# Three one-pass products in the expert down projection, x transposed one block further ahead, and the scatter-add in two halves

## The diff under test

- The down projection becomes three products of fp32r parts. ScalarE makes the high part of the down weights (two pieces of 1024 columns for each expert) and of the transposed hidden rows, VectorE the low parts.
- The transposes of x move from the head of the body (block b+2) to behind the transposes of the hidden rows, and are for block b+3; the copies of x and its gather move one block ahead with them.
- ScalarE and VectorE keep expert numbers that an earlier body of the same four has loaded, and load one new number in a body.
- The scatter-add of a block becomes two indirect DMAs of 512 columns with a semaphore each; each waits for its own half of the block before and for its own copy out of PSUM. The tables of row numbers for it are made once.
- In the bodies of ScalarE and VectorE one piece of the gate and up weights stands ahead of the copies, and three pieces and the pieces of the down weights stand behind them.

```diff
+        half_all = slot_mem[:, 1024:1024 + 2 * (MAXBLK + 8)].bitcast(I32)
...
+        hs_b = [bias_t[:, 3072:3072 + F], gate_row[:, 0:F]]
+        hsT_hi = parts("hsT_hi", 36992, 2 * F)
+        hsT_lo = nc.alloc_sbuf_tensor_at("hsT_lo", [P, 2 * F], F32R, offset=gate_at + 4 * F)[:, :]
+        dn_lo = parts("dn_lo", NGU * GU, NDN * DN)
+        dn_hi = parts("dn_hi", 32768, 2 * DN)
...
+        def expert_at(eng, known, b, u, ahead):
+            if u == 0 and ahead == min(known["ahead"]):
+                known["at"] = {}
+            if u + ahead not in known["at"]:
+                known["at"][u + ahead] = expert_of(eng, b + ahead)
+            return known["at"][u + ahead]
...
             pe.wait_ge(s["hs_ready"], b + 2)
-            pe.wait_ge(s["hsT_ev"], b + 1)
+            pe.wait_ge(s["hsT_lo_ready"], b + 1)
             for k in range(KF):
-                mm = pe.transpose(ps[7][:, P * k:P * k + P], hs2[par][:, P * k:P * k + P], ident)
+                mm = pe.transpose(ps[7][:, P * k:P * k + P], hs_b[par][:, P * k:P * k + P], ident)
             mm.then_inc(s["hsT_done"], 1)
         def down(pe, b, par, e):
-            pe.wait_ge(s["dn_here"], e + 1)
-            pe.wait_ge(s["hsT_ev"], b + 2)
+            pe.wait_ge(s["dn_lo_ready"], DN_PIECES * e + DN_PIECES)
+            pe.wait_ge(s["hsT_lo_ready"], b + 2)
             pe.wait_ge(s["y_evA"], b + 1)
             pe.wait_ge(s["y_evD"], b + 1)
             for n in range(2):
                 for k in range(KF):
-                    mm = pe.matmul(ps[4 + n][:, :], hsT2[par][:, P * k:P * k + P], dn_cols(e, k, n), start=(k == 0), stop=(k == KF - 1))
+                    cols = slice(F * par + P * k, F * par + P * k + P)
+                    hi, lo = dn_cols(dn_hi, 2, e, k, n), dn_cols(dn_lo, NDN, e, k, n)
+                    for i, (hp, wp) in enumerate(((hsT_hi, hi), (hsT_hi, lo), (hsT_lo, hi))):
+                        mm = pe.matmul(ps[4 + n][:, :], hp[:, cols], wp, start=(k == 0 and i == 0), stop=(k == KF - 1 and i == 2))
             mm.then_inc(s["y_done"], 1)
...
+        def dn_split_hi(act, b, e, pieces):
+            act.wait_ge(s["dn_here"], e + 1)
+            for j in pieces:
+                act.activation(dn_hi[:, bass.ds((e % 2) * DN + j * DN_PIECE, DN_PIECE)], raw_dn[:, bass.ds((e % NDN) * DN + j * DN_PIECE, DN_PIECE)],
+                               ACT.Copy).then_inc(s["dn_hi_ready"], 1)
+        def dn_split_lo(dve, b, e, pieces):
+            for j in pieces:
+                dve.wait_ge(s["dn_hi_ready"], DN_PIECES * e + (1 + j))
+                dve.tensor_tensor(dn_lo[:, bass.ds((e % NDN) * DN + j * DN_PIECE, DN_PIECE)], raw_dn[:, bass.ds((e % NDN) * DN + j * DN_PIECE, DN_PIECE)],
+                                  dn_hi[:, bass.ds((e % 2) * DN + j * DN_PIECE, DN_PIECE)], ALU.subtract).then_inc(s["dn_lo_ready"], 1)
...
         def copy_hT(act, b, par):
             act.wait_ge(s["hsT_done"], b + 2)
-            act.activation(hsT2[par], ps[7][:, 0:F], ACT.Copy).then_inc(s["hsT_ev"], 1)
+            if not (isinstance(b, int) and b < 2):
+                act.wait_ge(s["y_done"], b - 1)
+            act.activation(hsT_hi[:, F * par:F * par + F], ps[7][:, 0:F], ACT.Copy).then_inc(s["hsT_hi_ready"], 1)
...
+        def copy_hT_lo(dve, b, par):
+            dve.wait_ge(s["hsT_hi_ready"], b + 1)
+            dve.tensor_tensor(hsT_lo[:, F * par:F * par + F], ps[7][:, 0:F], hsT_hi[:, F * par:F * par + F], ALU.subtract).then_inc(s["hsT_lo_ready"], 1)
...
+            gather(pool, 4, 0, last_token)
             def body(b, u):
-                named, returns = idx_s[:, u % 2:u % 2 + 1], pool.to_reg(b + 1)
-                gather(pool, b + 4, u, last_token)
+                named, returns = idx_s[:, 2 * (u % 2):2 * (u % 2) + 2], pool.to_reg(b + 1)
+                gather(pool, b + 5, (u + 1) % 4, last_token)
                 copied, before = pool.to_reg(b + 2), pool.to_reg(16 * b)
                 pool.wait_ge(s["acc_first"], 16 * NT // 2)
-                pool.wait_ge(s["acc_out"], 16 * NT // 2)
-                pool.wait_ge(s["to_ready"], returns)
-                if not (isinstance(b, int) and b == 0):
-                    pool.wait_ge(s["y_out"], before)
-                pool.wait_ge(s["y_evA"], copied)
-                pool.wait_ge(s["y_evD"], copied)
-                pool.indirect_dma_start(out, bass.IndirectOffsetOnAxis(ap=named, axis=0),
-                                        y_sb[u % 2], None, bounds_check=last_token, oob_is_err=False, compute_op=ALU.add
-                                        ).then_inc(s["y_out"], 16)
+                for n, (copy, done) in enumerate((("y_evA", "y_outA"), ("y_evD", "y_outD"))):
+                    pool.wait_ge(s["acc_out"], 16 * NT // 2)
+                    if n == 0:
+                        pool.wait_ge(s["to_ready"], returns)
+                    if not (isinstance(b, int) and b == 0):
+                        pool.wait_ge(s[done], before)
+                    pool.wait_ge(s[copy], copied)
+                    pool.indirect_dma_start(out_half, bass.IndirectOffsetOnAxis(ap=named[:, n:n + 1], axis=0),
+                                            y_sb[u % 2][:, 512 * n:512 * n + 512], None, bounds_check=last_half, oob_is_err=False, compute_op=ALU.add
+                                            ).then_inc(s[done], 16)
             all_blocks(pool, nblk, body)
...
             turn_h(pe, 0, 0)
+            turn_x(pe, 2, 2)
             gate_up(pe, 1, 1, expert_of(pe, 1))
             def body(b, u):
-                turn_x(pe, b + 2, (u + 2) % 4)
                 down(pe, b, u % 2, expert_of(pe, b))
                 turn_h(pe, b + 1, (u + 1) % 2)
+                turn_x(pe, b + 3, (u + 3) % 4)
                 gate_up(pe, b + 2, u % 2, expert_of(pe, b + 2))
             all_blocks(pe, nblk, body)
...
             silu_act(act, 0, 0)
+            act.wait_ge(s["tok_w_out"], 16)
+            first_block(act, 0, 0, None, dn_split_hi, range(DN_PIECES))
             copy_hT(act, 0, 0)
+            first_block(act, 1, e1, 0, dn_split_hi, range(DN_PIECES))
+            copy_xT_act(act, 2, 0)
             first_block(act, 2, expert_of(act, 2), e1, split_hi, range(PIECES))
+            act_known = {"ahead": (1, 2, 3), "at": {}}
             def body(b, u):
                 silu_act(act, b + 1, (u + 1) % 2)
-                e, e_before = expert_of(act, b + 3), expert_of(act, b + 2)
-                copy_xT_act(act, b + 2, u % 2)
-                first_block(act, b + 3, e, e_before, split_hi, (0, 1))
+                e_last, e_before, e = (expert_at(act, act_known, b, u, ahead) for ahead in act_known["ahead"])
+                first_block(act, b + 3, e, e_before, split_hi, (0,))
                 act.wait_ge(s["y_done"], b + 1)
                 if not (isinstance(b, int) and b < 2):
-                    act.wait_ge(s["y_out"], 16 * b - 16)
+                    act.wait_ge(s["y_outA"], 16 * b - 16)
                 act.activation(y_sb[u % 2][:, 0:512], ps[4][:, :], ACT.Copy).then_inc(s["y_evA"], 1)
                 copy_hT(act, b + 1, (u + 1) % 2)
-                first_block(act, b + 3, e, e_before, split_hi, (2, 3))
+                copy_xT_act(act, b + 3, (u + 1) % 2)
+                first_block(act, b + 3, e, e_before, split_hi, (1, 2, 3))
+                first_block(act, b + 2, e_before, e_last, dn_split_hi, range(DN_PIECES))
             all_blocks(act, nblk, body)
...
+                pairs = half_all.rearrange("p (b n) -> p b n", n=2)
+                for n in range(2):
+                    step(dve.tensor_scalar(pairs[:, :, n], idx_all, 2.0, float(n), ALU.mult, ALU.add))
...
+            dve.sem_inc(s["hsT_lo_ready"], 1)
             dve.sem_inc(s["y_evD"], 1)
             copy_xT_dve(dve, 0, 0)
             copy_xT_dve(dve, 1, 1)
             e1 = expert_of(dve, 1)
             first_block(dve, 1, e1, 0, split_lo, range(PIECES))
             weigh(dve, 0, 0, 0)
+            first_block(dve, 0, 0, None, dn_split_lo, range(DN_PIECES))
+            copy_hT_lo(dve, 0, 0)
+            first_block(dve, 1, e1, 0, dn_split_lo, range(DN_PIECES))
+            next_rows(dve, 4, 0)
+            copy_xT_dve(dve, 2, 0)
             first_block(dve, 2, expert_of(dve, 2), e1, split_lo, range(PIECES))
+            dve_known = {"ahead": (1, 2, 3), "at": {}}
             def body(b, u):
-                weigh(dve, b + 1, (u + 1) % 4, expert_of(dve, b + 1))
-                next_rows(dve, b + 4, u)
-                copy_xT_dve(dve, b + 2, u % 2)
-                e, e_before = expert_of(dve, b + 3), expert_of(dve, b + 2)
+                e_last = expert_at(dve, dve_known, b, u, 1)
+                weigh(dve, b + 1, (u + 1) % 4, e_last)
+                next_rows(dve, b + 5, (u + 1) % 4)
+                e_before, e = (expert_at(dve, dve_known, b, u, ahead) for ahead in (2, 3))
+                first_block(dve, b + 3, e, e_before, split_lo, (0,))
                 dve.wait_ge(s["y_done"], b + 1)
```

(54 more changed lines are left out.)

## The computation

```python
# slots: for each expert its tokens, padded to whole blocks of 128
def expert_block(args):
    tok, w, e = args
    xb = h_pad[tok]                                   # 128 rows of 1024
    y = (jax.nn.silu(xb @ w_gate[e]) * (xb @ w_up[e])) @ w_down[e]   # 1024 -> 256 -> 1024
    return y * w[:, None].astype(y.dtype)

yb = lax.map(expert_block, (slot_tok, slot_w, block_expert))
routed = jax.ops.segment_sum(yb.reshape(n_slots, d), slot_tok, num_segments=n + 1)[:n]
return (routed + shared).reshape(b, s, d)
```

## Baseline

| | before |
|---|---|
| median of three runs | 1825.48 us |
| the profiled execution | 1828.08 us, span 1826.2 us |
| TensorE busy | 1765.9 us (97%) |
| VectorE busy | 1036.1 us (57%) |
| ScalarE busy | 710.3 us (39%) |
| GpSimd busy | 269.1 us (15%) |
| DMA | 324.21 MB, mean 178 GB/s |
| granted TensorE clock, mean | 0.992 |

### One profiled run, no edit

The page is one execution under the profiler, slowest core; times in us unless marked ns, Lnnn a source line. Parts: engine busy times, 40 slices in busy tenths (PEclk is TensorE's granted clock), DMA queues, the critical chain, the costliest instruction groups (busy, mean ns, idle before and its releaser), DMA issues.

```text
span 1826.2 us, 28779 instructions
## 1 busy us (share of the span) xinstructions
PE 1765.9 (97%) x7611; PEld 1245.7 (68%) x7612; DVE 1036.1 (57%) x1854; ACT 710.3 (39%) x1240; POOL 269.1 (15%) x210
## 2 busy tenths in 40 slices
PE   6999988999999999989999999999999999999998
PEld 5788865687888745544676767676776767676675
DVE  5388668685422215557645657555555555576553
ACT  5212338613411012211435555444444454455442
POOL 0000000000000000000122232233222222222222
PEclk9999989999999999999999999999999999999999
DMA  4211111011131131502678999967787798889972
GB/s 159 93 47 47 41 30 41 7 53 35 52 138 53 44 130 70 214 34 92 213 252 255 306 305 370 344 210 269 229 313 246 255 306 264 277 310 354 349 248 45
DMA packets 99223, 324.21 MB, mean 178 GB/s; under 512 B 15392, under 2 KB 48288, under 8 KB 74208
## 3 DMA queue, kind: packets, MB, share of 16 engines
q1 hardware_dynamic: 69104, 242.94, 35.0%
q0 software_dynamic: 28048, 73.20, 16.9%
q10 hardware_dynamic: 2016, 7.34, 1.0%
HBM read 299.02 MB, written 56.89 MB: 195 GB/s over the span
## 4 chain that ended last, share of the span: by engine, by line
PE 86%; DMA 6%; DVE 3%; ACT 2%; issue 1%; SPq 0%; ACTq 0%; DVEq 0%
PE ps L414 25%; PE ps L431 15%; PE ps L942 14%; PE ps L971 6%; DMA main<-w_up 5%; PE ps L855 5%; PE ps L886 5%; PE ps L401 4%; PE ps L868 2%; PE ps L960 2%; PE ps L1030 1%; PE ps L421 1%; PE ps L366 1%; ACT probs L539 1%; PE ps L378 1%
## 5 line engine op out<-in xcount | busy, mean ns | idle before, releaser
L431 PE MATMUL ps<-main,rest 128*128 x736 | 331.2, 593 | 0.6 <-ACT rest L558 0.6
L459 DVE TENSOR_TENSOR w_lo<-main,w_hi (+1 forms) x256 | 296.5, 1217 | 26.3 <-ACT w_hi L453 26.3
L414 PE MATMUL ps<-w_hi,x_hi 128*128 (+1 forms) x752 | 302.3, 402 | 4.5 <-DVE x_lo L685 3.6
L414 PE MATMUL ps<-w_hi,x_lo 128*128 (+1 forms) x752 | 295.5, 393 | 0.0
L414 PE MATMUL ps<-w_lo,x_hi 128*128 (+1 forms) x752 | 294.9, 392 | 0.0
L453 ACT ACTIVATE w_hi<-main (+1 forms) x256 | 256.9, 1060 | 38.9 <-SPq L299 38.4
L431 PEld LDWEIGHTS ps<-main,rest 128*128 128x128 f32 x736 | 132.7, 190 | 132.8 <-issue 132.8
L694 DVE SCALAR_TENSOR_TENSOR rest<-rest,ps 128x256 f32<-128x256 f32 x93 | 61.7, 664 | 201.0 <-ACT rest L578 200.0
L414 PEld LDWEIGHTS ps<-w_hi,x_hi 128*128 128x128 f32 x752 | 142.2, 189 | 33.5 <-issue 6.6
L685 DVE TENSOR_TENSOR x_lo<-ps,x_hi 128x512 fp32r<-128x512 f32 x188 | 121.0, 685 | 74.4 <-ACT x_hi L554 74.4
L414 PEld LDWEIGHTS ps<-w_hi,x_lo 128*128 128x128 f32 x752 | 142.0, 189 | 30.3
(11 more groups left out here) (249 smaller groups left out, 2461.2 us busy)
## 6 DMA issues: line engine op xcount, KB each, us to landing
main<-w_gate SPq DMA_DIRECT2D x64, 1024.0 KB, 6.8
main<-w_up SPq DMA_DIRECT2D x64, 1024.0 KB, 9.4
main<-w_down SPq DMA_DIRECT2D x64, 1024.0 KB, 11.7
g_raw<-w_in SPq DMA_DIRECT2D x16, 512.0 KB, 3.8
x_first<-x SPq DMA_DIRECT2D x8, 512.0 KB, 7.6
ag_raw<-w_in SPq DMA_DIRECT2D x8, 512.0 KB, 7.2
wo_sb<-w_o SPq DMA_DIRECT2D x1, 4096.0 KB, 15.5
main<-x SPq DMA_DIRECT2D x8, 512.0 KB, 3.4
```

Source lines behind the costliest of these rows:

```text
L414: mm = pe.matmul(ps[2 + par][:, :], xp[:, cols], gu_cols(wp, e, k), start=(k == 0 and i == 0), stop=(k == KD - 1 and i == 2))
L431: mm = pe.matmul(ps[4 + n][:, :], hsT2[par][:, P * k:P * k + P], dn_cols(e, k, n), start=(k == 0), stop=(k == KF - 1))
L459: dve.tensor_tensor(w_lo[:, bass.ds((e % 2) * GU + j * PIECE, PIECE)], raw_gu[:, bass.ds((e % NGU) * GU + j * PIECE, PIECE)], w_hi[:, bass ...
```

## On the chip

The kernel now needs 0.74% less time.

The changed kernel takes 1814.06 us (median of 11 runs) against 1826.91 us for the kernel before in the same sessions; the ratio is 0.9926, 95% interval 0.9911 to 0.9940, so about 13.5 us less. One execution of each kernel took far longer (3032.9 and 2554.81 us) and is left out of the ratio.

What follows compares the result with a forecast made beforehand. TensorE was taken to bound the block loop at 10.0 us a block. 1825.5 - 66 (TensorE) + 29 (VectorE) + 4 (prologue) = 1793, with a few microseconds for DMA waits 1796 us; range 1774 to 1818 us.

Steps and rivals of the forecast that it cites:

- TensorE saves 0.72 us a block, 66 us in all: Down projection on TensorE: twelve fp32r products take 2.72 us instead of 3.44, saving 66 us over 92 blocks.
- VectorE's splitting bodies take 10.3 us and cost 29 us: VectorE bodies that split weights: two more pieces make some 10.3 us against TensorE's 9.28, losing 29 us in all.
- A few microseconds for DMA: DMA waits that meet engines without slack: a few microseconds, taking the sum from 1793 to 1796 us.
- The prologue costs 4 us: Before the block loop: two experts' down pieces ahead of block 2's make the prologue longer, about 4 us.
- GpSimd had the time for a second scatter: Scatter-add on GpSimd: the two half scatters cost time that GpSimd has; no cost in the sum.
- Moving x a block ahead: Handling of x, moved a block ahead: claimed to cost nothing.
- The prediction's strongest way to the other side: Register work and waits bring 64 splitting bodies to 11 us, 64 us more, some 54 back: 1835 us; slower: chance 0.13.

## Afterwards

### Why the prediction was right in direction and wrong in size

The forecast was 1796 us, 29 us faster, between 1774 and 1818; measured were 1814.06 us, 13.5 us faster. The sum had four terms. They are compared here with the block loop of one profiled execution of each kernel, 92 periods from block to block; "above 9.28" is what these periods hold beyond 9.28 us each, the length of an unstalled block after the change.

- **TensorE saves 0.72 us a block, 66 us in all.** Right. An unstalled block went from 10.0 to 9.28 us, and with the float32 down projection put back alone, all else as changed, the kernel took 1828.26 us, a ratio of 0.9998 to the kernel before. With the limits below lifted, TensorE ran all but 2.9 us of the loop at 9.28 us a block.
- **VectorE's splitting bodies take 10.3 us and cost 29 us.** The body was right, its price was too low. VectorE makes two more pieces in each body that splits an expert's weights. With the up weights' loads cut to an eighth, so that no weights come late, most periods in runs of one-block experts are 10.1 us and about every fourth 10.8 to 11.1. But 45.0 us stay above 9.28, 42.1 more than with VectorE's added weight pieces left out as well. Of these, 24.1 are TensorE's waits for VectorE, in the place where 29 was forecast, and 19.6 are something the sum had no term for: after each wait the first gate and up product comes 1.53 us behind the hidden-row transposes and not 1.01, in 37 of 92 periods. In the changed kernel it is 39 periods and 20.6 us, beside 34.3 us of waits.
- **A few microseconds for DMA.** This is the step that failed most. The sum had 3 us for it (1793 to 1796). With VectorE's low parts of the down weights left out, so that the 29 us should have come back, the kernel took 1811.61 us and the loop still held 60.9 us above 9.28; with the up loads cut as well it held 2.9. So DMA alone, with VectorE relieved, is worth 58.0 us of the loop, and beside VectorE's limit it adds 14.7 us to the loop (898.8 to 913.4) and 17 us to the time. In two runs of experts with one block each (16 periods), the 16 DMA engines were busy all the time already before the change, at 352 to 353 GB/s, so that a faster TensorE had little to win there. Those 16 periods even grew by 12.0 us: 165.5 before, 177.5 after. With short up loads they took 165.4, with VectorE relieved instead 178.7. Of the 12.0 us, 3.8 go with the granted clock: in three of these periods it fell to the lower level after waits of TensorE of 2.3 to 2.5 us, and with short up loads it did not. The trace before had the signs: ScalarE waited 38.4 us in all for weights, four periods near 1700 us took 11.1 to 12.4 us, and the DMA share was 0.98 over 1600 to 1740 us and 0.91 over 960 to 1200, where an average over full and slack blocks hides the full ones.
- **The prologue costs 4 us.** It cost less, and how much is open. The block loop's first hidden-row transposes start at 880.5 us after and at 881.9 before, so nothing is lost ahead of it. Its first period was 12.66 us before and is 9.57 after, but before it held a stretch at the lower clock (883.9 to 887.3 us, granted clock 0.50) and after it does not. The next three periods hold 2.2 us above 9.28, and these go when VectorE's added weight pieces are left out; the pieces of the prologue and those of the bodies are not told apart there. It is a small term.

Nor do the two large prices add up as the sum had them: VectorE's limit alone costs 42.1 us of the loop, DMA's alone 58.0, both together 56.8.

The main cause of the measured outcome: the three products save some 66 us of TensorE's time, and about 49 of them go back (59.7 us above 9.28 after the change, 10.7 above 10.0 before), mostly where an expert's weights are split, because two limits of nearly the same height, above TensorE's 9.28 us, stand behind one another. One is VectorE (9.7 us of work and a wait of up to 1.2), the other DMA, which brings 3 MB of weights for each expert beside gather and scatter. Lifting VectorE's alone (no low part of the down weights) gave 2.5 us, which is not clear of noise, DMA's alone (short up loads) 17 us, both together 55 us (1758.75 us). Neither share can be read from one trace, since each limit hides behind the other: with VectorE relieved, its waits for scatters to land rose from 5.1 to 84.7 us, in blocks that had run without a stall.

The Trainium skill, DMA: Bandwidth & Descriptors, section Specifications, gives about 358 GB/s as the HBM limit for a NeuronCore. The full stretches here, of 70 to 98 us, moved 343 to 358 GB/s, which is near it; that this limit is what held them, no run here shows.

Two smaller steps held. GpSimd had the time for a second scatter: with one scatter of 1024 columns a block the kernel took 1819.35 us, no faster. Moving x a block ahead, held expert numbers and halves together brought nothing without the products (1828.26 us). The order on VectorE mattered: with the first piece of the weights behind the copies as well, its body had 1.31 us of waits for ScalarE's parts and took 11.14 us, and the kernel took 1832.86 us.

The prediction's strongest way to the other side, register work and waits that bring splitting bodies to 11 us, came true in those 16 periods alone (11.1 us on average), and there because of DMA: with short up loads they average 10.3 us, without VectorE's added weight pieces 11.2. Register work shows in about every fourth of them, 10.8 to 11.1 us with short up loads.

### What to carry to other kernels

Before a bounding engine is made faster, look at the stretches in which its next rival runs at full, not at an average over the loop: here DMA was at 1.00 in two runs of 16 of the 92 blocks, and they alone lost 12.0 us where the products should have won 11.5. When relieving one suspect brings nothing, relieve the other and both before acquitting it; 2.5 and 17 us alone were 55 us together. And a wait on an engine that was running without gaps can cost more than its length: here it was some 0.5 us more for each.

### What the runs showed of the hardware

- A TensorE that had waited for VectorE took 0.52 us more from the hidden-row transposes to the next block's first product (mostly 1.53 us for 1.01; 39 times in the changed kernel, 20.6 us in all), with 0.22 to 0.27 us of it as a gap that nothing released. What fills that time was not tested.
- In the two long runs of the changed kernel, in which one-block experts follow one another, the granted clock was 0.98 and 0.96, against 1.00 before; with short up loads it was 1.00 again. The loss lies in three stretches at the lower level (0.50 to 0.51), each behind a gap of TensorE of 2.25 to 2.51 us, in which products started 0.43 us apart instead of 0.23. In the first long run before TensorE had no gaps; in the second it was idle for 3.5 of 98 us and kept its clock. In the changed kernel a gap of 2.15 us at 1756 us was followed by no fall, so the length of a gap alone does not tell it.
- Two scatters of 512 columns took more queue time than one of 1024 (18.1% of the engines' span for 16.5%) and yet held the copies out up far less (5.1 us on VectorE and 4.5 us on ScalarE for 30.2 and 92.6).
